# Order of weight splits, residual sums and activation chunks at the ends of two output projections

### What does this kernel compute?

```python
# first block, each layer
x = x + jnp.concatenate([y_moba, y_mlstm, y_swa], axis=-1) @ w_out
u = rms_norm(x, ln2) @ w_up
return x + jnp.square(jax.nn.relu(u)) @ w_down
# second block, each layer
merged = g[:, :, 0] * (o_na @ w_branch_na[l]) + g[:, :, 1] * (o_sw @ w_branch_sw[l])
x = x + merged @ w_out[l]
x = x + 0.5 * swiglu(rms_norm_2(x, ffn2_norm[l]), ffn2_w_gate[l], ffn2_w_up[l], ffn2_w_down[l])
```

### What was edited?

In the first block, for the last four output chunks, ScalarE splits weight units up to RING ahead of the units used (before: RING - 1), does so ahead of the chunk, and splits none at the last chunk. VectorE adds both residual sums of the first half before the four chunks of that half; for the last four it adds the residual first, then splits up to RING ahead (before: RING - 2, and RING - 3 at the last chunk), then does the chunk, with no split at the last. In the second block VectorE makes one of the two splits ahead of the last two mixings, and the other behind the last merged chunk. No arithmetic is changed.

```diff
--- before.py
+++ after.py
@@ -1246,10 +1246,11 @@
             for n in range(DC):
                 if n >= OUT_HALF or n % 2 == 0:
                     b.mark("x_new")
-                act_chunk(act, b, act_a, gain, n)
                 if n >= OUT_HALF:
                     b.unit += 1
-                    act_split(act, b, b.unit + RING - 1)
+                    if n < DC - 1:
+                        act_split(act, b, b.unit + RING)
+                act_chunk(act, b, act_a, gain, n)
                 act_square(act, b, n)
             layer_over(b, LAYER1)
 
@@ -1537,15 +1538,16 @@
                 xs = x[:, 2 * m:2 * m + 2, :].rearrange("p c s -> p (c s)")
                 nc.vector.tensor_tensor(xs, acc[2 + m][:, :], xs, ALU.add).then_inc(s["x_new"], 1)
                 b.mark("x_new")
-                dve_chunk(dve, b, act_a, gain, 2 * m)
-                dve_chunk(dve, b, act_a, gain, 2 * m + 1)
+            for n in range(OUT_HALF):
+                dve_chunk(dve, b, act_a, gain, n)
             for n in range(OUT_HALF, DC):
                 b.unit += 1
                 src = (acc[1], acc[0], sc[0], sc[1])[n - OUT_HALF]
-                dve_split(dve, b, b.unit + RING - (3 if n == DC - 1 else 2))
                 dve.wait_ge(s["units_used"], b.unit)
                 nc.vector.tensor_tensor(x[:, n, :], src[:, 0:S], x[:, n, :], ALU.add).then_inc(s["x_new"], 1)
                 b.mark("x_new")
+                if n < DC - 1:
+                    dve_split(dve, b, b.unit + RING)
                 dve_chunk(dve, b, act_a, gain, n)
             b.mark("sq_ready", DC)
             b.mark("sq_added", DC - 1)
@@ -2112,7 +2114,7 @@
             for n in range(DC):
                 if n % 2 == 0:
                     b.unit += 2
-                    dve_split(dve, b, b.unit + RING - 1)
+                    dve_split(dve, b, b.unit + RING - (2 if n == DC - 2 else 1))
                     wait(dve, value(b, "tile_done", n // 2 + 1))
                 else:
                     dve.wait_ge(s["units_used"], b.unit)
@@ -2125,6 +2127,7 @@
                 if n >= 1:
                     dve_merged(dve, b, n - 1)
             dve_merged(dve, b, DC - 1)
+            dve_split(dve, b, b.unit + RING - 1)
             b.marks["tile"] = 4 * (b.at("tile") // 4 + 1)
             layer_over(b, LAYER2)
             gain = pcol2[:, l, C2_FFN2:C2_FFN2 + DC]
```

### Where does the old version spend its time?

The page is one execution under the profiler, slowest core; times in us unless marked ns, Lnnn a source line. Parts: engine busy times, 40 slices in busy tenths (PEclk is TensorE's granted clock), DMA queues, the critical chain, the costliest instruction groups (busy, mean ns, idle before and its releaser), DMA issues.

```text
span 1682.4 us, 25649 instructions
## 1 busy us (share of the span) xinstructions
PE 1659.2 (99%) x9974; PEld 1452.3 (86%) x9974; DVE 1234.0 (73%) x1982; ACT 988.1 (59%) x1656; POOL 193.5 (12%) x173
## 2 busy tenths in 40 slices
PE   7999999999999999999999999999999999999999
PEld 5788888878888888888888988888888888998888
DVE  7777765777776567876777878767776677778774
ACT  5776654577665455554577665545554466765542
POOL 2621000162100000000521000000000242100000
PEclk9999999999999999999999999999999999999999
DMA  7625555542656555556524555555555643445553
GB/s 281 202 101 208 181 212 192 210 149 101 253 185 210 192 199 182 194 200 244 206 102 146 179 184 191 199 203 191 185 197 201 251 166 127 140 176 196 198 200 126
DMA packets 62014, 313.97 MB, mean 187 GB/s; under 512 B 22681, under 2 KB 24349, under 8 KB 25286
## 3 DMA queue, kind: packets, MB, share of 16 engines
q1 hardware_dynamic: 60374, 303.92, 50.8%
q0 software_dynamic: 1232, 4.22, 0.8%
q10 hardware_dynamic: 288, 4.19, 0.7%
HBM read 311.24 MB, written 7.36 MB: 189 GB/s over the span
## 4 chain that ended last, share of the span: by engine, by line
PE 91%; ACT 4%; DVE 3%; issue 1%; DMA 0%; SPq 0%; DVEq 0%; ACTq 0%
PE acc L417 46%; PE acc L419 24%; PE acc L406 4%; PE acc L408 4%; PE acc L407 4%; DVE w_lo L392 2%; ACT w_hi L383 1%; PE acc L426 1%; PE acc L428 1%; PE acc L427 1%; PE tp L830 1%; PE tp L814 1%; ACT work L863 1%; PE sc L803 1%; PE acc L573 0%
## 5 line engine op out<-in xcount | busy, mean ns | idle before, releaser
L392 DVE TENSOR_TENSOR w_lo<-raw,w_hi 128x1024 fp32r<-128x1024 f32 (+1 forms) x564 | 680.4, 1214 | 296.6 <-ACT w_hi L383 294.8
L383 ACT ACTIVATE w_hi<-raw 128x1024 fp32r<-128x1024 f32 (+1 forms) x564 | 583.2, 1039 | 185.4 <-PE acc L419 120.4
L417 PE MATMUL acc<-act_a,w_hi 128*128 128x512 f32 x1440 | 506.0, 395 | 1.2 <-DVE w_lo L392 1.2
L417 PE MATMUL acc<-hidden,w_hi 128*128 128x512 f32 x1216 | 421.8, 391 | 0.0
L419 PE MATMUL acc<-act_a,w_lo 128*128 128x256 f32 x1440 | 402.9, 280 | 0.0
L419 PE MATMUL acc<-hidden,w_lo 128*128 128x256 f32 x1216 | 340.5, 280 | 0.0
L417 PEld LDWEIGHTS acc<-act_a,w_hi 128*128 128x128 f32 x1440 | 269.5, 187 | 64.0 <-issue 5.3
L419 PEld LDWEIGHTS acc<-act_a,w_lo 128*128 128x128 f32 x1440 | 272.0, 189 | 0.1
L417 PEld LDWEIGHTS acc<-hidden,w_hi 128*128 128x128 f32 x1216 | 227.4, 187 | 49.9
L591 ACT COPY part<-acc 128x256 f32<-128x256 f32 x272 | 100.8, 371 | 281.2 <-PE acc L419 280.2
L417 PE MATMUL acc<-act_b,w_hi 128*128 128x512 f32 x688 | 239.4, 392 | 0.0
(11 more groups left out here) (234 smaller groups left out, 2064.9 us busy)
## 6 DMA issues: line engine op xcount, KB each, us to landing
raw<-in_slabs SPq DMA_DIRECT2D x282, 1024.0 KB, 4.8
na_skew<-in_rpb SPq DMA_DIRECT2D x32, 128.0 KB
na_bias<-na_skew ACTq DMA_DIRECT2D x2, 2048.0 KB, 8.3
t_skew<-t_by_distance POOLq DMA_DIRECT2D x2, 1024.0 KB, 14.0
t_bias<-t_skew POOLq DMA_DIRECT2D x1, 2048.0 KB, 10.9
x_res<-in_x SPq DMA_DIRECT2D x1, 1024.0 KB, 4.9
out_x<-x_res SPq DMA_DIRECT2D x8, 128.0 KB, 4.9
prow<-in_prow SPq DMA_DIRECT2D x1, 518.0 KB
```

The lines of the kernel that those rows point to most:

```text
L383: nc.scalar.activation(w_hi[u % RING][:, 0:n], raw[j % RAW][:, (u % 2) * HALF:(u % 2) * HALF + n], ACT.Copy).then_inc(s["unit_hi"], 1)
L392: nc.vector.tensor_tensor(w_lo[u % RING][:, 0:n], raw[j % RAW][:, (u % 2) * HALF:(u % 2) * HALF + n], w_hi[u % RING][:, 0:n].bitcast(F32), ...
L417: nc.tensor.matmul(bank[:, :], wh, src[:, c + i, :, :].rearrange("p i s -> p (i s)"), start=first and i == 0, stop=False, skip_group_check ...
```

### How fast was the old version?

| | before |
|---|---|
| median of 3 runs | 1684.64 us (1684.19 to 1685.14) |
| profiled execution | 1684.24 us, span 1682.4 us |
| TensorE matmul busy | 1659.2 us (99%) |
| TensorE weight load busy | 1452.3 us (86%) |
| VectorE busy | 1234.0 us (73%) |
| ScalarE busy | 988.1 us (59%) |
| DMA | 313.97 MB, mean 187 GB/s |
| granted TensorE clock | full in all 40 slices |
| chain that ended last | PE 91%, ACT 4%, DVE 3% |

### What did the forecast say?

The prediction took TensorE, 99% busy, to bound the kernel. Two stalls of about 1.0 us and two of about 0.9 us sum to 3.8 us, so 1684.6 - 3.8 = 1680.8 us, range 1679.6 to 1683.2.

### What happened to the run time?

The edit hardly moved the run time (-0.26%).

| | before | after |
|---|---|---|
| median | 1684.94 us (1684.19 to 1685.58, 9 runs) | 1680.65 us (1680.14 to 1680.97, 9 runs) |
| ratio after / before | | 0.9974, 95% interval 0.9965 to 0.9982 |
| profiled execution | 1684.24 us, span 1682.4 us | 1680.14 us, span 1678.3 us |

The kernel is 4.3 us faster (1684.94 - 1680.65), 0.26%. The work is the same; the page of the kernel after counts the same 25649 instructions and 313.97 MB, and the chain that ended last is now 97% TensorE (91% before).

The account below looks back on a forecast made before the run.

Parts of the forecast that it names:

- The sum, 3.8 us: Ends of first block's output projection and second block's mixing, in two layers each: 2 x 1.0 + 2 x 0.9 us back.
- Saved time is passed on: Behind the four places: TensorE-bound stages should pass the saved 3.8 us on to the end of the kernel.
- One split moved behind the last mixings covers the second block's stall: End of second block's mixing: moving one split of about 1.15 us gives about 0.9 us back, twice.
- The cause is that VectorE still owes three splits: End of first block's output projection: 4.03 us of owed splits cause the stall; with one left, about 1.0 us back, twice.
- Both fit: First block's output projection: ScalarE and VectorE have about 1.9 and 2.0 us of work per unit against TensorE's 2.88 us.
- The rival: First block: two splits ahead of the fifth chunk delay later chunks, up-projection loses some 1.5 us net, about 1687.6 us; slower 0.04.

### Why was the prediction right, and where its account was short?

**The main cause.** The kernel is 4.3 us faster because TensorE, which bounds it, no longer stands still in four places: at the end of the first block's output projection the time from the first up-projection tile's start to the next tile's fell from 3.79 to 2.83 us and from 3.78 to 2.84 us in its two layers, and in the second block the time from the first matmul on merged chunks to the feed-forward fell from 23.96 to 23.04 us, twice. That is 3.74 us of 4.1 us between the profiled spans. With the first block's part alone the kernel took 1682.53 us and with the second's alone 1683.15 us, beside 1684.63 us for the kernel before, and each shortened only its own two places.

**The sum, 3.8 us (1680.8 us), against a median of 1680.65 us.** The prediction took about 1.0 us for each of the two places in the first block and 0.9 us for each in the second; the traces have 0.95 and 0.92, together 3.74 us. This step was right. The medians differ by 4.3 us, 0.5 us more than forecast, and that the forecast time still came within 0.15 us of the measured one is in part luck: the forecast started from a median of 1684.64 us for the kernel before, and that of nine runs is 1684.94 us. The sizes came from gaps between starts of TensorE's instructions, not from the idle column: the row had 0.61 us idle where the step between starts was 0.90 us instead of 0.12, since a matmul's recorded duration (0.28 us) is longer than the step.

**Saved time is passed on.** Right: the list of TensorE's waits after the change has no new entry. The kernel after is 0.20 us ahead of the kernel before when the first of the four places begins (130.78 us), 2.23 us ahead when TensorE starts on merged chunks in the second block (931.86 against 934.09 us), and 4.1 us ahead at the end of the span.

**One split moved behind the last mixings covers the second block's stall.** Right: VectorE's last mixings come 1.08 us earlier against TensorE (0.16 us ahead of its first matmul on merged chunks before, 1.24 us after), and no matmul waits for a merged chunk any more. The moved split runs at 934.04 us, and nothing waits for it.

**"The cause is that VectorE still owes three splits."** The prediction put the first block's stall down to three weight splits that VectorE still had to do behind the last activation chunk. This account was too simple, and of the prediction's own steps it is the one that failed. Three runs show it, all judged by the stretch that fell from 3.79 to 2.83 us:

- With the old depth, so that three splits still stood behind the last chunk, but the new order, and GpSimd's adds of squares cut to two columns, the stall was all but gone: the stretch took 2.97 us and the kernel 1681.57 us.
- With the splits further ahead in the old order (as far as that order allows: on VectorE one unit less than in the kernel after) it grew to 4.13 us and the kernel took 1683.86 us, since splits ahead of the residual sums made the last activation chunk late: TensorE waited 1.03 us for it.
- With the new order and the old depth, GpSimd left as it is, it was 3.53 us, a gain of only 0.26 us a layer (the kernel took 1682.43 us), because VectorE then issued the first of the three splits 0.05 us behind a GpSimd add, and the split took 1.77 us instead of about 1.2.

So with the old depth what counted was how late the *first* owed split ends, and not that there are three. Three things make it late: splits that stand ahead of residual sums, the chunks that thereby come late, and GpSimd. The order cures the first two. The greater depth takes the first split behind the last chunk off TensorE's path: in the kernel after, the last split ahead of that chunk ended at 130.63 us, TensorE began the next tile at 133.61 us, and the split behind the chunk began only at 133.68 us without TensorE waiting for it. Both together give 0.95 us a layer. That last split ahead of the chunk, in the kernel after:

```profile
129.42 1.21 DVE L392 TENSOR_TENSOR w_lo<-raw,w_hi 128x1024 fp32r<-128x1024 f32 x1
```

**"Both fit": ScalarE and VectorE were given about 1.9 and 2.0 us of work per unit, against 2.88 us of TensorE.** They did fit, but VectorE with less room than that. The rows of the kernel before add up to 2.13 us for it (a split of 1.23, a residual sum of 0.42, a chunk of 0.48). In the kernel after, three of the chunk instructions (L457) took 0.95 to 0.96 us instead of 0.48, each beside a GpSimd add, and VectorE, with no idle time between, needed 2.35 us from one residual sum to the next (126.73, 129.08, 131.42 us). The lines of the kernel after:

```profile
126.73 0.41 DVE L1547 TENSOR_TENSOR x_res<-acc,x_res 128x256 f32<-128x256 f32 x1
...
129.08 0.41 DVE L1547 TENSOR_TENSOR x_res<-sc,x_res 128x256 f32<-128x256 f32 x1
...
130.42 0.79 POOL L479 TENSOR_TENSOR sumsq<-sumsq,sq_tile 128x256 f32<-128x256 f32 x1 [1.55 <-ACT sq_tile L449]
...
130.55 0.95 DVE L457 SCALAR_TENSOR_TENSOR act_a<-x_res,pcol,act_a 128x256 fp32r<-128x256 f32 x1
```

**The rival, that two splits ahead of the fifth chunk push all later chunks back (1687.6 us).** It did not come about. The sixth chunk's residual sum was indeed late: it ran at 126.73 us, 1.55 us behind the end of TensorE's last matmul for it. But VectorE needs 2.35 us a unit against TensorE's 2.88 us, so the seventh sum was 1.02 us behind and the eighth, at 131.42 us, only 0.48 us. No split stands ahead of the last chunk, which ended at 132.91 us, before TensorE wanted it (133.25 us). The rival's mechanism is real all the same: with splits further ahead but in the old order, ahead of the residual sums, it cost 0.35 us a layer, and that kernel took 1683.86 us.

### What carries over to other kernels?

Where the bounding engine stands still for one instruction, ask what the helper engine does in the few microseconds before, and give the urgent small operation (a residual sum) precedence over the long prefetch, but make the prefetch deep enough that the next unit doesn't hang on one that ends just in time. The two are worth trying together: here the order alone gave 0.26 us a layer, as much more depth as the old order allows gave -0.35 us, and both 0.95 us. For effects of a microsecond in a long kernel, compare the starts of the same instructions in two traces; with 95% intervals about 3 us wide, the times alone could not have told most of these variants apart.

### What did the runs show of the hardware?

**VectorE and GpSimd hold each other up.** An operation of VectorE with two inputs in SBUF that is issued while a GpSimd add runs is held up: 1.77 us instead of about 1.2 for a split, 0.95 instead of 0.48 for a chunk. The ends fit a wait until the add is over: the split ended 1.08 us behind the add, the chunks 0.28 to 0.29 us. In the other order it is GpSimd that waits. In the kernel before, an add that starts while a split runs takes 1.47 us instead of 0.74, and ends 0.59 us after the split:

```profile
125.95 1.23 DVE L392 TENSOR_TENSOR w_lo<-raw,w_hi 128x1024 fp32r<-128x1024 f32 x1 [0.46 <-ACT w_hi L383]
...
126.30 1.47 POOL L479 TENSOR_TENSOR sumsq<-sumsq,sq_tile 128x256 f32<-128x256 f32 x1 [1.61 <-ACT sq_tile L449]
```

In the kernel before with the adds cut to two columns, such an add, which alone takes 0.20 us, took 0.93 us when it came 0.35 us behind the start of a split, and ended 0.06 us behind it; so it waited the split out, small as it was:

```profile
126.45 1.22 DVE L392 TENSOR_TENSOR w_lo<-raw,w_hi 128x1024 fp32r<-128x1024 f32 x1 [0.46 <-ACT w_hi L383]
126.80 0.93 POOL L479 TENSOR_TENSOR sumsq<-sumsq,sq_tile 128x2 f32<-128x2 f32 x1 [2.15 <-ACT sq_tile L449]
```

The residual sum, whose other input is in PSUM, kept its 0.42 us at 130.18 us in the kernel before, while an add was on GpSimd from 129.38 to 130.85 us:

```profile
129.38 1.47 POOL L479 TENSOR_TENSOR sumsq<-sumsq,sq_tile 128x256 f32<-128x256 f32 x1 [1.61 <-ACT sq_tile L449]
130.18 0.42 DVE L1547 TENSOR_TENSOR x_res<-sc,x_res 128x256 f32<-128x256 f32 x1
```

The Trainium skill, page "SBUF — State Buffer", section "Who interferes with whom", says that a VectorE instruction with two SBUF inputs contends with a GpSimd instruction that reads SBUF, that one with at most one SBUF input (outside the two-port modes) does not, and that "Issue order, not op shape, decides who blocks." These rows agree with all three.

**The start of the program moves the time by itself.** TensorE's first projection begins with a step of 0.22 us between matmuls and goes over to 0.12 us, at about 15.4 us in the kernel after, 16.2 us in the one before, and only behind 18 us in the one with more depth and the old order, though nothing is changed there. In the kernel before:

```profile
15.78 0.42 PE L408 MATMUL acc<-w_hi,act_a 128*128 128x264 f32 x1
16.00 0.42 PE L406 MATMUL acc<-w_hi,act_a 128*128 128x264 f32 x1
16.22 0.36 PE L407 MATMUL acc<-w_lo,act_a 128*128 128x264 f32 x1
```

The latest was 1.1 us behind the kernel before, at the same matmul, by 18.3 us. That is more than one of the four places is worth (0.92 to 0.96 us), and one reason why a single time, or a median of few, says little here. The profile's granted clock reads 1.00, the 2.4 GHz level, from 12 to 20 us in all three, so the rows show only the step and not its cause. The Trainium skill, page "TensorE: Matmul & The Clock Gate", section "Part 1: The HAM clock gate", says that the point at which the matmuls of a kernel get fast differs from run to run. The three starts agree with that, but each is one profile of another kernel.
